# The down projections of a two-layer decoder trunk: another order of the last eight outputs, and the first chunk's norm spread over the last four

### What does this kernel compute?

```python
def swiglu(h, wg, wu, wd):
    return (jax.nn.silu(h @ wg) * (h @ wu)) @ wd

for i in range(DEPTH):
    h = h + 0.5 * swiglu(rms_norm(h, norm_ffn_a[i]), ffn_a_wg[i], ffn_a_wu[i], ffn_a_wd[i])
    hn = rms_norm(h, norm_mix[i])
    mix = ...        # layer 0: sparse top-k attention and differential attention; layer 1: dilated windows
    h = h + mix
    h = h + 0.5 * swiglu(rms_norm(h, norm_ffn_b[i]), ffn_b_wg[i], ffn_b_wu[i], ffn_b_wd[i])
    gate = jax.nn.sigmoid(rms_norm(h, norm_ple[i]) @ ple_gate[i])
    h = h + gate * (p[i] @ ple_proj[i])
return rms_norm(h, final_norm)
```

### What was edited?

It reorders the last eight outputs of a down stage from (4a 5a 4b 5b)(6a 7a 6b 7b) to 4a 5a 6a 7a 4b 5b 6b 7b, where the number is the feature block and the letter the chunk. The first chunk's norm, which stood partly after output 6b and partly after 7b, is now placed at parts of outputs 5b, 6b and 7b. The code below is for all eight down stages.

```diff
 def down_steps(l, ab, h, nxt):
     a, b = 2 * h, 2 * h + 1
+    norm = norm_end(nxt, a)
     due = []
-    for d2 in range(4):
-        d = 2 * d2
-        for dd, c in ((d, a), (d + 1, a), (d, b), (d + 1, b)):
-            for part in range(8):
-                yield ("D", l, ab, h, dd, c, part)
-                if part == 6 and dd == 6 and c == b:
-                    yield from norm_end(nxt, a)[:2]
-                if part == 3:
-                    yield from due
-                    due = []
-            if dd % 2:
-                due = [("SQ", nxt, c, d2)] + ([("HS", c, l, d2)] if ab == 0 else [])
-            elif d2 == 3 and c == b:
-                yield from norm_end(nxt, a)[2:4]
-    yield from norm_end(nxt, a)[4:]
+    outs = [(d + k, c) for d in (0, 2) for c in (a, b) for k in range(2)] + [(d, c) for c in (a, b) for d in range(4, 8)]
+    for d, c in outs:
+        for part in range(8):
+            yield ("D", l, ab, h, d, c, part)
+            if part == 3:
+                yield from due
+                due = []
+            if c == b and (d, part) in ((5, 2), (5, 7), (6, 3), (6, 7), (7, 3)):
+                take = 2 if (d, part) == (5, 2) else 1
+                yield from norm[:take]
+                norm = norm[take:]
+        if d % 2:
+            due = [("SQ", nxt, c, d // 2)] + ([("HS", c, l, d // 2)] if ab == 0 else [])
     yield from due
```

### Where does the old version spend its time?

One profiled execution on the slowest core, in us unless ns is written; L12 is line 12 of the kernel. 1 busy time (PEld: TensorE's weight loads), 2 busy tenths in 40 slices (PEclk: granted clock), 3 DMA queues, 4 the chain that ended last, 5 costly groups with the idle time before them and its releaser, 6 DMA issues.

```text
span 3140.4 us, 40048 instructions; the slowest of 8 cores (3124.6 to 3140.4 us)
## 1 busy us (share of the span) xinstructions
PE 2937.9 (94%) x15216; PEld 1278.7 (41%) x15216; DVE 1734.4 (55%) x2683; ACT 1391.9 (44%) x1890; POOL 389.6 (12%) x710
## 2 busy tenths in 40 slices
PE   7999898989899989999888999899999999999997
PEld 2444333433334433433322444444444445544443
DVE  2114898359789987822389423562127524774216
ACT  2111366645466556667565413652110215863114
POOL 0000033101112211200010000210010001210000
PEclk9999999999999999999999999999999999999999
DMA  7447633457534335452446644645468844667433
GB/s 138 81 91 174 157 72 69 122 133 171 109 60 76 65 48 86 84 114 64 120 101 131 131 81 85 136 90 94 77 136 173 191 81 90 179 154 143 76 62 84
DMA packets 166414, 339.97 MB, mean 108 GB/s; under 512 B 55120, under 2 KB 77392, under 8 KB 166224
## 3 DMA queue, kind: packets, MB, share of 16 engines
q0 software_dynamic: 55168, 189.36, 35.9%
q1 hardware_dynamic: 111056, 148.05, 15.7%
HBM read 463.78 MB, written 62.91 MB: 168 GB/s over the span
## 4 chain that ended last, share of the span: by engine, by line
PE 73%; DVE 12%; ACT 6%; issue 4%; DMA 3%; POOL 0%; SPq 0%; DVEq 0%; ACTq 0%; POOLq 0%
PE pp L1266 73%; DVE hn L1705 3%; ACT eX L1545 2%; DVE I L1705 2%; DVE t L1702 1%; DVE mk L1710 1%; DMA qO<-qk_s 1%; DVE stg L1803 1%; ACT L1545 1%; DVE act L1702 1%; DVE ptmp L1702 1%; DMA QA<-fm_s 1%; ACT rb L1545 1%; DMA h<-xT 1%; DMA fm_s<-stg 1%
## 5 line engine op out<-in xcount | busy, mean ns | idle before, releaser
L1266 PE MATMUL pp<-hn,w 128*128 128x512 bf16 x7232 | 1636.7, 382 | 54.5 <-DVE hn L1705 18.6
L1266 PEld LDWEIGHTS pp<-hn,w 128*128 128x128 bf16 x7232 | 693.5, 98 | 939.7 <-issue 71.2
L1266 PE MATMUL pp<-act,w 128*128 128x512 bf16 x2816 | 650.5, 383 | 12.0 <-DVE act L1702 6.2
L1702 DVE TENSOR_TENSOR act<-sg,pp 128x512 bf16<-128x512 f32 x352 | 239.9, 685 | 635.4 <-PE pp L1266 606.0
L1545 ACT ACTIVATE sg<-pp 128x512 f32<-128x512 f32 x416 | 246.9, 596 | 720.7 <-PE pp L1266 711.4
L1266 PEld LDWEIGHTS pp<-act,w 128*128 128x128 bf16 x2816 | 261.5, 98 | 350.3 <-issue 53.6
L1545 ACT ACTIVATE sq<-h 128x1024 bf16<-128x1024 f32 x144 | 151.6, 1057 | 412.7 <-DVE h L1705 235.2
L1545 ACT ACTIVATE eX<-pp 128x1024 bf16<-128x1024 f32 (+1 forms) x270 | 254.4, 966 | 172.0 <-PE pp L1266 170.7
L1705 DVE SCALAR_TENSOR_TENSOR hn<-h,gsb,rstd 128x512 bf16<-128x512 f32 x256 | 174.7, 746 | 79.6 <-ACT rstd L1545 79.6
L1705 DVE SCALAR_TENSOR_TENSOR h<-pp,h 128x512 f32<-128x512 f32 x128 | 88.2, 689 | 228.4 <-PE pp L1266 227.7
L1705 DVE SCALAR_TENSOR_TENSOR I<-rb,WI,I 128x512 f32<-128x512 f32 (+3 forms) x280 | 187.8, 671 | 21.5 <-ACT rb L1545 14.1
(11 more groups left out here) (115 smaller groups left out, 2232.0 us busy)
## 6 DMA issues: line engine op xcount, KB each, us to landing
w<-ffn_a_wg POOLq DMA_DIRECT2D x44, 512.0 KB, 6.5
w<-ffn_a_wu POOLq DMA_DIRECT2D x44, 512.0 KB, 8.2
w<-ffn_b_wg POOLq DMA_DIRECT2D x44, 512.0 KB, 6.4
w<-ffn_b_wu POOLq DMA_DIRECT2D x44, 512.0 KB, 8.3
w<-ffn_a_wd POOLq DMA_DIRECT2D x32, 512.0 KB, 7.2
hs<-h SPq DMA_DIRECT2D x32, 512.0 KB, 4.8
h<-hs SPq DMA_DIRECT2D x32, 512.0 KB, 8.5
w<-ffn_b_wd POOLq DMA_DIRECT2D x32, 512.0 KB, 7.0
```

Source lines behind the costliest of these rows:

```text
L1266: return pe.op(eng.matmul(out, lhsT=lhsT, rhs=rhs, start=start, stop=stop))
L1702: return dve.op(eng.tensor_tensor(out=out, in0=a, in1=b, op=op))
```

### How fast was the old version?

| | |
|---|---|
| median of 3 runs | 3152.36 us |
| the profiled execution | 3141.94 us; span of its slowest core 3140.4 us |
| TensorE busy | 2937.9 us, 94% of the span |
| VectorE, ScalarE busy | 1734.4 us (55%), 1391.9 us (44%) |
| TensorE on the chain that ended last | 73% of the span |
| mean granted TensorE clock of that core | 0.983 |
| all waits of TensorE put down to `hn` | 33.2 us, 47 times |

### Faster or slower?

The edit hardly moved the run time (-0.46%).

The kernel after takes 3134.63 us (median of 7 runs), the kernel before 3148.15 us in the same comparison. The ratio is 0.9954, with a 95% interval of 0.9941 to 0.9968: 10 to 19 us faster, 14.5 us at the middle. A die of the chip runs slower in some executions; the ratios leave those out, so I use them and not the medians, and of the run with an eighth of the input's columns only the four cores of the other die are read. The forecast of 3129 us (range 3110 to 3147) stood against 3152.36 us, so it was a gain of 23 us.

A forecast was written before the change was run, and what follows sets the result against it. TensorE was taken to wait for the first chunk's norm at stage ends: 22.1 us less 3.5 leaves 18.6; clock and square make about 26.5; less 4, net 22 to 23 us. Forecast 3129 us, range 3110 to 3147 us.

The forecast's parts named there:

- The waits at the eight ends: At the ends of the eight down stages TensorE waits for the first chunk's norm; these 22.1 us would go.
- The second end taken as lost: At the second end TensorE would come sooner to the queries' load, which the norm doesn't move; 3.5 us taken as lost.
- Nothing for the weight tiles that the new order frees in bunches: Weight tiles of the last two output pairs, freed in two bunches at least 9 us ahead of the end, cost nothing.
- The clock's credit of 6 us: Low granted clock after the first end's wait and around the fourth's would recover, giving 3 us at each.
- The shorter wait for the differential attention's square: At the fourth end, the wait at 1545.79, partly behind norm multiplications on VectorE, would shorten, giving 2 us more.
- the 4 us for the norm's sums among the attention's scores: In two stages with differential attention, norm sum matmuls share a PSUM bank with scores and may wait; 4 us for both.
- The forecast's way to the other side: Next stage's weights late at several of eight starts, 3 to 5 us each, and mid-stage norm stalls attention; then 3165 us.

### Why the prediction held, and which of its terms were off

**The waits at the eight ends (right).** The forecast was that TensorE's 22.1 us of waits for the first chunk's norm would go. This step held. The gaps between the stages' last residual and the next stage's first work shrank by 22.2 us in total, 3.7 us at the first mixer projection and 2.1 us at three of the embedding gates. With the order alone and the norm left at the end, they shrank by 0.0 us. The main cause of the gain is the norm's new place.

**The second end taken as lost (right there, but the first projection lost more).** The forecast let 3.5 us go at the second projection, because TensorE there also waits for the queries' load, which the norm doesn't move. Its opening took 3.7 us longer after a start 2.5 us earlier, and the wait for that load rose on core 7 from 2.97 to 4.00 us. What the forecast missed is the first projection: it priced nothing there behind the removed wait. From the stage's last residual to its last rotary product this projection took 87.3 us before and 91.8 us after, though it started 3.7 us earlier. That is 8.2 us given back, and it is the main cause of the gain being 14.5 and not 23 us.

The mechanism isn't only that the projection comes sooner to its rotary table. The table itself lands later. It is requested at the same point, 1.7 us behind the stage's last matmul for its second half, but took 26.1 us to land where it took 17.0 us before. A projection that starts 3.7 us early needs the two halves 15.6 and 19.2 us behind that matmul. They used to be there at 15.9 and 18.6 us, and came at 20.2 and 27.7 us. With the table loaded ahead of the stage, the waits for it were gone and the projection took 87.8 us, though the row stores' waits grew. With the input of the later chunks cut to an eighth, it took 88.6 us on four cores (90.9 us on the same cores without the cut), by the row stores' waits alone: the table took 27.7 us to land all the same. With the norm moved alone, in the old order of the outputs, it already took 24.6 us; with the order changed alone, 17.7 us.

What slowed the table is in part inferred. The earlier start lets TensorE free three weight tiles of 512 KB sooner, and GpSimd asks for them 7.4 us behind the stage's last matmul, where it was 11.1 to 14.1 us: now well before the table has landed. The table's time followed this point over the runs and their cores: requests at 7.4 us went with 24.1 to 28.8 us to land (three kernels, among them the two that delay or cut the input), at 9.1 us with 20.1 to 29.8 us, at 11.1 us with 16.7 to 25.8 us, at 12.8 us or later with 14.1 to 18.8 us. No run held the weight tiles back, so their share isn't isolated.

**Nothing for the weight tiles that the new order frees in bunches (about right).** With the order changed alone, the first projection, from the stage's last residual to its last rotary product, went from 87.3 to 88.9 us. The cores' ranges (84.1 to 89.1 and 84.4 to 91.4 us) overlap almost wholly, so the cost lies between nothing and some 2 us.

**The clock's credit of 6 us (most of the clock came, the time didn't at these two places).** The forecast counted 3 us each at the first and the fourth end, since the granted clock there was 0.50 from 270 to 276 us and 0.64 on average over 14 us. Right behind the two ends the clock did recover. These are windows of core 7 in the kernel after (length, busy time of each engine, granted clock, DMA share, GB/s):

```profile
270.00:276.00 6.00, 6.00 (x56) 3.27 (x55) 0.27 (x1) 3.72 (x16) 1.59 (x3) 1.00 1.04 225
281.00:285.00 4.00, 3.82 (x10) 1.43 (x11) 0.12 (x1) 0.00 (x0) 0.00 (x0) 0.57 1.01 188
1545.00:1565.00 20.00, 15.28 (x71) 5.55 (x68) 5.06 (x8) 10.70 (x19) 1.60 (x5) 1.00 0.91 202
```

The 64 matmuls behind the first end took 11.06 us on this core before and 8.11 us after. Part of the fall only moved: from 281 to 285 us, behind short waits for the second chunk's norm, the clock is 0.57, where it was 1.00 before. What the clock withheld is a stretch's length times one minus its mean granted clock. In the 40 us around the first end that was 2.8 us before and 1.0 us after, in the 35 us around the fourth 5.3 and 1.5 us, and over the whole span 51.7 and 46.4 us (means of the eight cores, one execution each). So some 5 of the 6 us of clock came. But both stretches lead into a wait for a DMA, and TensorE only came to it sooner. Around the fourth end this is seen in the timeline of core 7, where ScalarE stands still for the values' store and TensorE for ScalarE:

```profile
1564.13 0.66 ACT L1544 ACTIVATE vos<-pp 128x256 bf16<-128x256 f32 x2 [4.68 <-DMA vs<-vos]
...
1565.76 0.61 PE L1265 MATMUL pp<-QA,KA 64*128 64x512 bf16 x2 [5.17 <-ACT eX L1544]
```

A median store of these values took 2.9 us to land in this stretch before and 10.7 us after. The credit should have been taken only where the stage behind it is bound by TensorE. Whether some of it is in the 5.1 us won in many small terms elsewhere stays open.

**The shorter wait for the differential attention's square (2 us, right), and the 4 us for the norm's sums among the attention's scores (too dear).** The forecast charged 4 us because these sums share a PSUM bank with attention scores. The wait of 3.52 us before that square's sum became 1.6 us on core 7. The last four outputs of the two stages with differential attention took 0.4 us more in one and 1.7 us less in the other. The price of 4 us for the shared PSUM bank didn't appear.

Summed up, the ends give 22.2 us as forecast, and the first three projections take back 8.0, 3.7 and 1.1 us, where 3.5 us were forecast and 6 us of clock were to come on top. The forecast's way to the other side, weights late at several starts for 3 to 5 us each, was near in kind, since transfers did hold up the starts; but it was the table, the stores and the queries that came late. The range of 3110 to 3147 us would have held any gain from 5 to 42 us, so that the time fell into it says little for the single terms: the gain itself is 8.5 us short of the forecast, and it would be shorter still without the small gains elsewhere.

The Trainium skill, "DMA: Bandwidth & Descriptors", section "Queues, rings and completion order", says that each DMA engine serves the queues it has work for in turn, packet by packet. The trace agrees as far as it can show it: in the first projection's opening, from 265 to 300 us, the core's DMA engines are busy for a share of 0.99 on core 7 at 175 GB/s, with GpSimd's weight loads and SyncE's table, stores and input all under way. When the weight tiles are asked for sooner, the table, which another engine issued, takes 26.1 instead of 17.0 us. No run shows the turns themselves.

### What carries over to other kernels?

A wait removed at a stage's end is worth its length only where the next stage doesn't soon wait for something that the same end triggers. Before counting it, list the loads issued at that point (tables, operands of the next mixer, stores that free a buffer) and compare each one's landing with the first use. Don't take the landing times over from the kernel before: here they would have been in time. An earlier start also brings later requests forward, and these share the DMA engines with the transfer that is waited for, so ask which requests move too. When the DMA engines are full in that stretch, freeing one transfer moves the wait to the next one; price the stretch as a whole.

### What did the runs show beyond what was expected?

- The rotary table, requested at the same point in both kernels, took 9 us longer to land once the stage behind it started 3.7 us sooner.
- Taking the table out of a full stretch gave half of the loss back and moved the rest: the longest wait for the row stores grew from 3.8 to 9.7 us on core 7. Cutting the input gave 2.3 to 3.2 us back and left the table's wait whole.
- Delaying four input loads by 12 to 30 us made the first projection's stretch no shorter: 93.7 against 91.8 us.
- A wait of 3.52 us at the first end was followed by a granted clock of 0.50 (1.2 GHz) in some cases and not in others. On core 7 of the kernel before, 64 matmuls after it took 11.06 us; on the same core with the order changed alone, the same wait was followed by the same 64 in 8.11 us. In one and the same execution of the kernel before, cores 0 and 4 kept 1.00 after this wait and the other six did not.
